# Moving the copy of the attention output one step later in ScalarE's program

## The edit

In ScalarE's program the copy of mixed to `o_turn` is taken for unit u-4 in step u (it was u-3) and stands first in the step, ahead of the flip copy. The turning of the output on TensorE and its scaling on VectorE move from unit u-4 to u-5, and all programs run one step more. TensorE's product with the values stays at unit u-3 (`WEIGH` is unchanged at 4, and that loop keeps its `u - WEIGH + 1`).

```diff
-        FLIP, WEIGH, OUT, STEPS = 2, 4, 4, N + 4
+        FLIP, WEIGH, OUT, STEPS = 2, 4, 5, N + 5
...
         @block.scalar
         def _(act):
             for u in range(STEPS):
+                v = u - WEIGH
+                if 0 <= v < N:
+                    act.wait_ge(weighed, v + 1)
+                    if v >= 2:
+                        act.wait_ge(o_turned, v - 1)
+                    act.activation(o_turn[:, v % 2, :], mixed_ps[:, 0:P], ACT.Copy).then_inc(o_copied, 1)
                 if 0 <= u - FLIP < N:
                     v = u - FLIP
                     act.wait_ge(flipped_ps, 2 * v + 1)
                     if 2 * v >= FLIPS:
                         act.wait_ge(weighed, v - FLIPS // 2 + 1)
                     act.activation(flip_to(v, 0), flip_from(v, 0), ACT.Copy).then_inc(copied[0], 1)
-                v = u - WEIGH + 1
-                if 0 <= v < N:
-                    act.wait_ge(weighed, v + 1)
-                    if v >= 2:
-                        act.wait_ge(o_turned, v - 1)
-                    act.activation(o_turn[:, v % 2, :], mixed_ps[:, 0:P], ACT.Copy).then_inc(o_copied, 1)
                 if u < N:
                     b, r = units[u][0], u % STATS
                     act.wait_ge(bounded, u + 1)
```

## What the kernel has to compute

```python
def _window_attention(q, k, v, sink):          # blocks of 128 queries, up to 384 keys
    s = jnp.where(valid, einsum(qb, kw) * HEAD_DIM ** -0.5, NEG_INF)
    m = jnp.maximum(jnp.max(s, axis=-1, keepdims=True), sb)
    p = jnp.exp(s - m)
    denom = jnp.sum(p, axis=-1, keepdims=True) + jnp.exp(sb - m)
    return einsum(p / denom, vw)

def row_block(rb):                             # neighbourhood attention
    s = einsum(qb, kb) * scale + bias
    p = jax.nn.softmax(jnp.where(valid, s, NEG_INF), axis=-1)
    return einsum(p, vb)

x = x + concat([rmsnorm(oa), rmsnorm(ob)]) @ w_out
x = x + expert_choice_ffn(rmsnorm(x))          # 16 experts, SwiGLU
y = rmsnorm(x)
```

## Baseline

| | before |
|---|---|
| median of 3 runs | 2540.03 us (2536.96 to 2540.89) |
| the profiled execution's own time | 2536.96 us |
| its span | 2535.2 us |
| TensorE, VectorE, ScalarE, GpSimd busy in the span | 2458.3, 1683.0, 1472.2, 161.2 us |
| o_turn copies, first and last start | 332.4 and 520.0 us |
| idle of ScalarE just before an o_turn copy, waiting for mixed | 21.0 us in 77 waits |
| idle of VectorE before at_raw, waiting for the score, 330 to 520 us | 11.0 us in 41 waits |

### Its profile

The page is one execution under the profiler, slowest core; times in us unless marked ns, Lnnn a source line. Parts: engine busy times, 40 slices in busy tenths (PEclk is TensorE's granted clock), DMA queues, the critical chain, the costliest instruction groups (busy, mean ns, idle before and its releaser), DMA issues.

```text
span 2535.2 us, 42579 instructions
## 1 busy us (share of the span) xinstructions
PE 2458.3 (97%) x16082; PEld 2201.6 (87%) x16082; DVE 1683.0 (66%) x2550; ACT 1472.2 (58%) x2081; POOL 161.2 (6%) x165
## 2 busy tenths in 40 slices
PE   8999999989949999999999999999999999999997
PEld 7888867667739999898999989899998989999896
DVE  6354279954677666676766667676666767666676
ACT  4333278877645556565555656555565655556574
POOL 0000000000010101011010101101010110101010
PEclk9999999999969999999999999999999999999999
DMA  5343254454456767676676767667676766767695
GB/s 187 109 140 110 73 173 158 143 198 138 137 200 232 253 232 245 230 253 229 248 252 232 245 231 253 230 245 254 231 243 231 254 230 245 253 233 243 230 321 214
DMA packets 99668, 542.37 MB, mean 214 GB/s; under 512 B 11072, under 2 KB 15552, under 8 KB 49408
## 3 DMA queue, kind: packets, MB, share of 16 engines
q1 hardware_dynamic: 92192, 515.30, 57.7%
q0 software_dynamic: 7392, 25.96, 4.6%
HBM read 500.32 MB, written 40.89 MB: 213 GB/s over the span
## 4 chain that ended last, share of the span: by engine, by line
PE 70%; DVE 1%; DMA 0%; issue 0%; ACT 0%; POOL 0%; DVEq 0%; ACTq 0%; POOLq 0%
PE ex_gate_ps L1854 16%; PE ex_up_ps L1854 16%; PE ex_gate_ps L1856 7%; PE ex_up_ps L1856 7%; PE ex_up_ps L1868 2%; PE ex_down_ps L1868 2%; PE ex_down_ps L1869 2%; PE ex_down_ps L1870 2%; PE ex_down_ps L1871 2%; PE ex_up_ps L1870 2%; PE ex_up_ps L1872 2%; PE ex_down_ps L1872 2%; PE ex_up_ps L1869 2%; PE ex_up_ps L1871 2%; PE ex_turn_ps L1829 1%; PE ex_turn_ps L1831 0%
## 5 line engine op out<-in xcount | busy, mean ns | idle before, releaser
L1706 DVE TENSOR_TENSOR ex_w_lo<-ex_w,ex_w_hi 128x2048 fp32r<-128x2048 f32 x384 | 879.9, 2292 | 460.4 <-ACT ex_w_hi L1623 459.0
L1623 ACT ACTIVATE ex_w_hi<-ex_w 128x2048 fp32r<-128x2048 f32 x384 | 733.4, 1910 | 221.3 <-PE ex_down_ps L1872 106.9
L1854 PE MATMUL ex_gate_ps<-ex_xt,ex_w_hi 128*128 128x384 f32 x2048 | 594.1, 360 | 1.5 <-DVE ex_xt L1712 1.5
L1854 PE MATMUL ex_up_ps<-ex_xt,ex_w_hi 128*128 128x384 f32 x2048 | 592.1, 359 | 0.0
L1856 PE MATMUL ex_gate_ps<-ex_xt,ex_w_lo 128*128 128x192 f32 x2048 | 513.7, 251 | 0.0
L1856 PE MATMUL ex_up_ps<-ex_xt,ex_w_lo 128*128 128x192 f32 x2048 | 512.7, 250 | 0.0
L1856 PEld LDWEIGHTS ex_gate_ps<-ex_xt,ex_w_lo 128*128 128x128 f32 x2048 | 392.5, 192 | 0.6
L1856 PEld LDWEIGHTS ex_up_ps<-ex_xt,ex_w_lo 128*128 128x128 f32 x2048 | 391.2, 191 | 0.0
L1854 PEld LDWEIGHTS ex_gate_ps<-ex_xt,ex_w_hi 128*128 128x128 f32 x2048 | 385.9, 188 | 2.3 <-issue 1.7
L1854 PEld LDWEIGHTS ex_up_ps<-ex_xt,ex_w_hi 128*128 128x128 f32 x2048 | 384.6, 188 | 0.0
L1641 ACT ACTIVATE ex_gate_low<-ex_gate_ps 128x384 f32<-128x384 f32 x128 | 63.0, 492 | 208.2 <-PE ex_gate_ps L1856 208.2
(11 more groups left out here) (316 smaller groups left out, 4057.1 us busy)
## 6 DMA issues: line engine op xcount, KB each, us to landing
ex_w<-in_w_experts SPq DMA_DIRECT2D x384, 1024.0 KB, 4.8
pj_w<-in_w_in SPq DMA_DIRECT2D x54, 512.0 KB, 3.6
at_bias<-in_near_bias SPq DMA_DIRECT2D x8, 1536.0 KB, 9.4
at_v_near<-v_scratch SPq DMA_DIRECT2D x24, 256.0 KB
o_scratch<-ld_out SPq DMA_DIRECT2D x24, 256.0 KB, 6.2
q_p<-in_x SPq DMA_DIRECT2D x12, 512.0 KB, 4.3
acc_scratch<-k_p SPq DMA_DIRECT2D x12, 512.0 KB, 5.1
h_scratch<-q_p SPq DMA_DIRECT2D x12, 512.0 KB, 2.9
```

Of the source, the lines that this page charges most:

```text
L1623: act.activation(w_hi[:, c % SLOTS, :], w[:, c % SLOTS, :], ACT.Copy).then_inc(hi_w, 1)
L1706: dve.tensor_tensor(w_lo[:, c % SLOTS, :], w[:, c % SLOTS, :], w_hi[:, c % SLOTS, :].bitcast(F32), ALU.subtract).then_inc(lo_w, 1)
L1854: nc.tensor.matmul(out[:, b, 0:2 * CAP], w_hi[:, slot, f], xt[:, k, :, :].rearrange("p h c -> p (h c)"), start=k == 0, stop=False)
```

## Forecast, written ahead of the run

TensorE bounds attention, but a two-step chain through the one mixed bank would outlast its steps: 11 us, 5 us and a microsecond or two, partly hidden, taken as 15 us over about 2540. Expected 2555 us, between 2544 and 2564.

## On the chip

New time over old: 1.0059, so slower.

| | before | after |
|---|---|---|
| median, 5 runs each | 2540.49 us | 2554.14 us (2553.07 to 2557.11) |
| ratio, with ten runs of the changed kernel (2553.07 to 2557.22 us) | | 1.0059, 95% interval 1.0047 to 1.0072 |
| profiled execution, its span | 2536.96, 2535.2 us | 2556.15, 2554.4 us |
| o_turn copies, first and last start | 332.4, 520.0 us | 333.9, 540.0 us |
| TensorE busy between 345 and 505 us | 159.41 us | 148.24 us |

The change costs 13.65 us by the medians of five. The ratio takes in five more runs of the changed kernel; the median of its ten is 2555.50 us, which makes the loss 15.0 us, between 0.47% and 0.72%. The two profiled executions lie 19.2 us apart, since the one of before is the fastest of its five, 3.5 us under their median, and the one of after lies 2.0 us over its own; sizes read from the pair are therefore on the high side, and the medians decide.

A forecast was written before the change was run, and what follows sets the result against it.

The forecast's parts named there:

- What bounds the stage: In the attention stage TensorE, busy 39.96 us of 40, sets the pace; ScalarE's 0.24 us wait is no limit.
- The ring: Attention chain of mixed, score, at_raw, bound, exponentials, copy, mixed again: 4.58 us, 2.29 a step where 2.12 was needed.
- How late the bank comes free: The one mixed bank is free near 423.3, while mixed wants to start at 422.82: some 0.4 us late.
- The size: Attention: 64 units with 384 keys lose 0.17 us each, 11 us; 32 with 256 keys 5 us; 15 in all.
- The drain: At the stage's end, one more step and w_out loads issued a step later cost a microsecond or two.
- The strongest objection: ScalarE, freed of 0.24 us, starts exponentials earlier, copy is in time: about 2540 us; within 0.2%, chance 0.10.

## Afterwards

### Why the prediction was right, and where a step of it missed

**The main cause.** In the attention stage, ScalarE's copy of the attention product out of its single PSUM bank was moved behind the exponentials of the previous step, so that TensorE's next product, whose place was not moved, has to wait for it: 11.1 us in 38 waits of the stage, where ScalarE had waited for TensorE before. With ScalarE's program alone put back, and the output still turned and scaled one step later, the kernel took 2542.20 us against 2539.59 for the kernel before and 2554.14 for the change: 11 to 12 of the 13.65 us lost come from the order on ScalarE, about 2.6 from the later output.

**What bounds the stage: right.** The forecast held that TensorE sets the pace of attention and that ScalarE's wait of 0.24 us before each copy, 21 us in all, was off the path. With the copy set between the two exponentials the wait vanished, TensorE was busy 159.45 us of 160 (159.41 before the change), and the kernel took 2541.21 us against 2539.06 for the one before: no gain.

**The ring: right.** Product, score, masking with maximum, bound, two exponentials, copy, product again was summed to 4.58 us over two steps, 2.29 a step, from the durations of the kernel before. In the changed kernel one such pair of steps reads 4.66 us, with the product waiting for the copy at both ends, and over 18 steps on 384 keys the mean is 2.29 us a step, as forecast. That the sum fits so closely is in part luck, since its terms erred both ways: from the score's start to the masking it took 0.95 us where the pair has 1.06, and from the product to the next score 0.88 where the pair has 0.80.

**How late the bank comes free: right in kind, too high in size.** The forecast first put this at some 0.4 us in a step, from the times of the old order, which in fact give 0.48 (423.3 against 422.82). In the changed kernel TensorE's waits for the copy are 0.29 us on average, and the view of waits has it waiting in 38 of 96 units. The forecast time was not built on this figure but on the ring.

**That the copy's place makes the difference: shown in both directions.** With the copy earlier by one exponential, between the two, the loss fell to the cost of the later output (2541.21 us). With it behind the copy of the turned probabilities (the flip), one instruction later, the loss grew to 59 us (2599.04 us), since the product then waited up to 0.7 us, in nearly every step. That growth was put at 40 us at most before the run: a one-step ring through the flip of the same step, 2.83 us, had been overlooked.

**The size: near.** A loss of 0.17 us was taken for each of the 96 units, and a part of that was taken off again for units that hide it, for 15 us in all with the drain. In the profiled pair the stretch from the first score to the last grew by 16.24 us, 0.17 a step; on 256 keys, where 0.17 was only an estimate, 12 steps grew from 1.71 to 1.86 us each. No discount shows there: with the drain the stage grew by 18.0 us in the pair, while the medians differ by 13.65. The forecast of 2555 us is 0.9 us from the measured 2554.14, and so close a hit is luck.

**The drain: its size and its path about right, two things on the way not foreseen.** The forecast gave the extra step and later weight loads a microsecond or two. From the last score to the first product of the output projection took 15.97 us before and 17.72 after, and at the end ScalarE waits 0.45 us for the second tile of w_out in both; the loads are issued 1.04 us later behind the last score than before. The forecast had neither the late reload of the first output tile (ScalarE waited 1.24 us for it, and the copy behind it held TensorE for 2.29 us) nor the clock (the last products ran at half of it, 1.12 us in place of 0.66). In the changed kernel these do not set the end, as ScalarE still has to wait for w_out behind them. With the later output alone no wait for w_out is left, the reload is waited for 2.26 us, and the distance is 18.41 us; that the reload sets it there is argued from these waits, not shown by a run. That kernel was 2.6 us slower than the one before (0.5 to 5.3 by its interval).

**The strongest objection** was that ScalarE, freed of its wait, would start its exponentials early enough for the copy to be in time. It could not: the exponentials now wait for the row bound (27.4 us in the stage: 14.3 and 13.1), and that bound hangs on the score behind the held product. Before the change these waits were 0.4 us in all.

**What stays open.** Two banks for the product, with everything else as in the changed kernel, were not run. With a second bank bought by a longer transpose of the output (one full one for two halves) the waits fell to 0.2 us, but TensorE's step grew to 2.28 us and the time stayed at 2554.19; the kernel before took 2552.19 with the same transpose. The stage grew by 18.0 us in the two profiled executions and the rest of their spans by 1.2; why the medians differ by only 13.65 is open.

### What to carry to other kernels

Before an engine's wait is moved out of the way, follow the buffer that it frees: with one buffer, a later copy delays the next writer, and every instruction put ahead of the copy joins the ring. Sum the ring over as many steps as it spans, and compare it with the step of the limiting engine; here 4.58 us against two steps of 2.12 told the result within a few us. Idle time on an engine that isn't the limit is no reserve: here 21 us of it could be removed without a gain, and removing it by a later copy made TensorE wait instead.

### What the runs showed of the hardware that was not expected

Turning a 128 x 128 fp32 tile in one full transpose took 0.33 us in the trace, two half transposes into two banks 0.23 to 0.25 together, and on a full TensorE the full one cost 13.1 us over 96 units, 0.14 each. That is more than the two durations differ by (0.08 to 0.10). In one step of each kernel, the time from the start of the flip to the start of this transpose is 0.46 us against 0.38, and from there to the start of the next product 0.25 against 0.19; together these are the 0.14. The Trainium skill, "TensorEngine Tiling (Array Packing)", section "Theoretical Speedup", allows up to a factor of two for tiles of 64 rows; the trace agrees in direction, with 1.3 to 1.4 times by the durations.

TensorE's granted clock was 1.00 up to 533 us, the engine then idled 2.29 us in the drain, and from 535.5 to 540 us the clock was 0.50, although the engine was busy 4.39 of these 4.50 us. In the kernel before, with gaps that were shorter (0.51 and 0.60 us between 515 and 518 us), it was still 1.00 from 517 to 520 us.
